# Sums of squares of an RMS norm folded to 64 partitions, with one product with ones in place of two

**Trace summary.** One profiled execution on the slowest core, in us unless ns is written; L12 is line 12 of the kernel. 1 busy time (PEld: TensorE's weight loads), 2 busy tenths in 40 slices (PEclk: granted clock), 3 DMA queues, 4 the chain that ended last, 5 costly groups with the idle time before them and its releaser, 6 DMA issues.

```text
span 4931.8 us, 70116 instructions; the slowest of 8 cores (4915.2 to 4931.8 us)
## 1 busy us (share of the span) xinstructions
PE 4779.1 (97%) x23944; PEld 2234.2 (45%) x23944; DVE 2346.8 (48%) x3831; ACT 1510.2 (31%) x2376; POOL 561.1 (11%) x609
## 2 busy tenths in 40 slices
PE   7999999999999999999995799999999999999998
PEld 2444444444444444555542344444444444444443
DVE  3333333332244444656666556655656565244444
ACT  2222223222121113444443243433344333111111
POOL 1000000000000002334334111111111110000000
PEclk9999999999999999999997899999999999999999
DMA  8141211112469553444333644444444443634553
GB/s 167 71 120 56 73 55 72 73 56 72 155 242 253 203 220 140 139 154 144 139 125 80 138 135 137 116 136 128 132 119 130 140 120 97 172 142 190 186 200 127
DMA packets 192301, 660.26 MB, mean 134 GB/s; under 512 B 19408, under 2 KB 50512, under 8 KB 163152
## 3 DMA queue, kind: packets, MB, share of 16 engines
q1 hardware_dynamic: 180432, 614.73, 36.4%
q0 software_dynamic: 11520, 41.06, 5.3%
HBM read 408.42 MB, written 288.36 MB: 141 GB/s over the span
## 4 chain that ended last, share of the span: by engine, by line
PE 91%; DMA 3%; DVE 3%; issue 2%; ACT 1%; POOL 0%; DVEq 0%; SPq 0%; ACTq 0%; POOLq 0%
PE bank L253 90%; DMA HT<-arena 2%; DVE arena L238 1%; PE bank L256 1%; DMA arena<-HT 1%; DVE arena L241 1%; ACT arena L235 1%; ACT L235 0%; DVE arena L247 0%; DVE arena L574 0%; DMA arena<-x 0%; POOL sst L238 0%; POOL arena L238 0%; DMA arena<-FB 0%; DVEq L118 0%
## 5 line engine op out<-in xcount | busy, mean ns | idle before, releaser
L253 PE MATMUL bank<-arena 128*128 128x512 bf16 (+1 forms) x23048 | 4728.3, 367 | 62.0 <-DVE arena L238 45.6
L253 PEld LDWEIGHTS bank<-arena 128*128 128x128 bf16 x23048 | 2168.8, 98 | 2525.6 <-issue 114.4
L238 DVE TENSOR_TENSOR arena<-bank,arena 128x512 bf16<-128x512 f32 (+1 forms) x896 | 618.3, 690 | 1282.0 <-PE bank L253 1074.6
L235 ACT ACTIVATE arena<-bank 128x512 bf16<-128x512 f32 (+1 forms) x1056 | 623.5, 595 | 1718.3 <-PE bank L253 1593.4
L235 ACT ACTIVATE arena<-arena 128x512 f32<-128x512 f32 (+1 forms) x1085 | 662.3, 625 | 1483.2 <-DVE arena L241 913.5
L238 DVE TENSOR_TENSOR arena<-arena 128x512 f32<-128x512 f32 (+2 forms) x592 | 402.5, 680 | 248.9 <-ACT arena L235 234.5
L241 DVE SCALAR_TENSOR_TENSOR arena<-bank,arena 128x512 f32<-128x512 f32 x256 | 177.0, 692 | 618.1 <-PE bank L253 575.6
L241 DVE SCALAR_TENSOR_TENSOR arena<-arena,nwt 128x512 bf16<-128x512 f32 (+1 forms) x512 | 363.0, 746 | 14.9 <-ACT arena L235 14.9
L238 POOL TENSOR_TENSOR arena<-arena 128x512 bf16<-128x512 f32 (+7 forms) x234 | 286.7, 1231 | 416.1 <-ACT arena L235 196.8
L235 ACT ACT_TABLE_LOAD x162 | 207.8, 1283 | 95.4 <-PE bank L253 84.3
L241 DVE SCALAR_TENSOR_TENSOR arena<-arena 128x8 bf16<-128x8 f32 (+2 forms) x252 | 153.1, 628 | 114.7 <-ACT arena L235 101.1
(11 more groups left out here) (25 smaller groups left out, 372.2 us busy)
## 6 DMA issues: line engine op xcount, KB each, us to landing
HT<-arena SPq DMA_DIRECT2D x352, 256.0 KB, 2.0
arena<-HT SPq DMA_DIRECT2D x64, 1408.0 KB, 12.3
H<-arena SPq DMA_DIRECT2D x32, 2048.0 KB, 7.3
arena<-H SPq DMA_DIRECT2D x31, 2048.0 KB, 9.5
arena<-x SPq DMA_DIRECT2D x30, 2048.0 KB, 9.2
out<-arena SPq DMA_DIRECT2D x15, 2048.0 KB, 7.4
U<-arena SPq DMA_DIRECT2D x16, 1024.0 KB, 4.8
arena<-U SPq DMA_DIRECT2D x16, 1024.0 KB, 5.0
```

The lines of the kernel that those rows point to most:

```text
L235: P.add("act", lambda e: e.activation(out=out, in_=in_, func=func, **kw), r=r, w=w)
L238: P.add(eng, lambda e: e.tensor_tensor(out=out, in0=in0, in1=in1, op=op), r=r, w=w)
L253: P.add("pe", lambda e: e.matmul(out, lhsT=lhsT, rhs=rhs, start=start, stop=stop), r=r, w=w)
```

**Timings so far.**

| | before |
|---|---|
| time, median of 3 runs | 4938.86 us (4932.75 to 5211.59) |
| profiled execution, its own time | 4933.68 us |
| its span, slowest core | 4931.8 us |
| TensorE products busy | 4779.1 us (97%), 23944 instructions |
| VectorE busy | 2346.8 us (48%), 3831 instructions |
| ScalarE busy | 1510.2 us (31%) |
| products with ones | 128, mean 390 ns |
| TensorE waits for the casts and copies of line 247 | 37.3 us in 6 waits (longest 21.6 us) |

**Task.**

```python
h = x
h = h + 0.5 * swiglu(rmsnorm(h, norm_ffn1), w_gate1, w_up1, w_down1)   # hidden width 2816
u = rmsnorm(h, norm_mix)
proj = u @ w_in
y_pool, y_hgrn = pool_mixer(...), hgrn2_bidirectional(...)            # recurrence both ways
h = h + concat([y_pool, y_hgrn]) @ w_out
h = h + 0.5 * swiglu(rmsnorm(h, norm_ffn2), w_gate2, w_up2, w_down2)
out = rmsnorm(h, norm_final)

def rmsnorm(x, w):
    return x * rsqrt(mean(x * x, axis=-1) + 1e-6) * w
```

**Modification.**

`hilo` copies the upper 64 partitions of ACC to the lower half of RS, adds them to the lower 64 of ACC, casts that sum to bf16 into the lower 64 partitions of HI, and writes the difference into the upper 64 partitions of HI. `pe` multiplies HI alone with the ones. In C, for all blocks but the first one computed, `pe`, `rs` and `out` come one slot later.

```diff
         def hilo(self):
-            cp(self.HI.ap, self.ACC.ap, self.ACC.pg(), self.HI.pg())
-            tt(self.LO.ap, self.ACC.ap, self.HI.ap, ALU.subtract, self.ACC.pg() + self.HI.pg(), self.LO.pg())
+            A, R, W = self.ACC, self.RS, self.HI
+            cp(R.ap[0:64], A.ap[64:128], A.pg(), R.pg())
+            tt(A.ap[0:64], A.ap[0:64], R.ap[0:64], ALU.add, A.pg() + R.pg(), A.pg())
+            cp(W.ap[0:64], A.ap[0:64], A.pg(), W.pg())
+            tt(W.ap[64:128], A.ap[0:64], W.ap[0:64], ALU.subtract, A.pg() + W.pg(), W.pg())
 
         def pe(self):
             b = banks[self.bank]
-            mm(b[:, :], ones[:], self.HI.ap, True, False, self.HI.pg() + [("ones",)], BK(self.bank))
-            mm(b[:, :], ones[:], self.LO.ap, False, True, self.LO.pg() + [("ones",)], BK(self.bank))
+            mm(b[:, :], ones[:], self.HI.ap, True, True, self.HI.pg() + [("ones",)], BK(self.bank))
...
             put(o + 28, nm.hilo)
-            put(o + 29, nm.pe)
+            e = 30 if i > 0 else 29
+            put(o + e, nm.pe)
             put(o + 29, lambda: sp(H2_d[b], H.ap, H.pg(), [("dram", "H2", b)], ("c", "h2s")))
-            put(o + 30, nm.rs)
+            put(o + e + 1, nm.rs)
             for k in range(8):
-                put(o + 31 + k // 2, lambda k=k: nm.out(H, u, k))
+                put(o + e + 2 + k // 2, lambda k=k: nm.out(H, u, k))
```

**Outcome.** Run time went up by 0.82%.

| | before | after |
|---|---|---|
| time, undisturbed executions | 4932.75 and 4938.86 us | 4975.16, 4976.30 and 4977.56 us |
| ratio after to before, 95% interval | | 1.0082 (1.0053 to 1.0111) |
| profiled execution, its own time | 4933.68 us | 4977.56 us |
| span, slowest core (core 4 in both) | 4931.8 us | 4975.8 us |

The change costs 0.8%, some 40 us. Ratios here leave out executions in which the cores of one die ran at a lower clock, so plain medians of all executions are not used.

What follows compares the result with a forecast made beforehand. The prediction took the product engine, TensorE, busy for 97% of the span, to bound the kernel. Down-stage loss 11, mixing-stage gain 6 and uncovered norms 7 summed to 12 us slower: 4949 us, range 4930 to 4964.

Steps and rivals of the forecast that it cites:

- moved one slot later: Mixing and second gate/up stage (C): product waits about 0.2 us, gaining about 0.4 us in each of 15 blocks, 6 us.
- 0.37 us lost a block: Down stages (B, D): TensorE waits 0.59 us for the longer VectorE chain, saves 0.22; 30 covered blocks lose 11 us.
- bare ends: Stage ends, among some six places where nothing covers the norm: the whole 1.33 us added at each, up to 8 us altogether.
- The assumption on 64 partitions: VectorE operations of the fold: 64 partitions take as long as 128, since the free size stays 512; chain about 2.70 us.
- the strongest way to a faster kernel: Half-partition operations hand over so much sooner that no covered block waits; 14 us and 4 us more kept, about 4925 us.
- its covered blocks: First gate/up stage (A): 0.19 us of waiting against 0.22 us saved, nothing over 13 blocks.
- the other bare places: Uncovered norms at starts, pairing and stage ends: 1.33 us added at each, part swallowed by DMA waits at the starts.

**Why the prediction was wrong.**

The main cause: the change bought 0.2 us of TensorE time for each norm with 1.3 us more of dependent VectorE work (the fold: copy and add ahead of cast and subtraction), and TensorE came to wait for VectorE in all four stages with norms. In B and D (the down stages) it waits at the product itself. In C (backward recurrence and second gate/up), where the norm was moved one slot later to cover the fold, it waits at transpositions farther on. In A (first gate/up) it waits at the first three norms, which nothing covers. In the medians of the cores B and D lost 17.4 us, C 15 us and A 9.7 us, of 46 us in all; on the slowest core 21 us, 18 us and 0.8 us, of 44 us. With the fold left out of B and D alone their blocks went from 38.87 back to 38.42 us; with the slot shift alone, and no fold, a block of C already took 98.1 us, about what it took with the whole change, against 96.83 us before.

- **C, the step that failed.** The prediction said that the norm "moved one slot later" would wait about 0.2 us and gain 0.4 us a block, 6 us in all. It followed the product only. The product did as forecast; but Ln and Exp, which follow it on ScalarE, were moved along, behind the next slot's Silu, which waits for TensorE (3.46 us in one block). The outputs of the norm, on VectorE, came later, ran beside GpSimd's products of the queries, and were stretched (four took 3.74 us instead of 2.73 us); the keys of the recurrence that follow them on VectorE came so late that the transpositions of the keys held TensorE up, 17.4 us in all on the slowest core against 0.4 us before. Instead of 0.4 us gained, 1.0 to 1.7 us were lost in a block. Moving the product alone, with Ln in its old place, brought a block to 97.0 us; so did leaving the late Ln and making GpSimd wait until the keys were written. With the fold and nothing moved, the product waited 1.85 us and a block took 98.25 us. In no arrangement that was run did the fold win time in C: 97.0 us was the best, against 96.83 us.
- **B and D, right but small.** The forecast was a wait of 0.59 us against 0.22 us saved, 0.37 us lost a block. Measured were 0.45 us: the chain took 2.78 us, not 2.70. The uncovered norms at the ends of B and D cost 1.1 and 1.4 us net, as forecast (1.3 us). Two blocks of B in which VectorE also casts two products of weights out of PSUM lost 1.0 us each, which the forecast did not look at. Forecast for B and D were 11 us and some 3 us of the bare ends; 17.4 us came.
- **The assumption on 64 partitions held.** Copy and cast took 0.42 us and the additions 0.68 us, as on 128; the strongest way to a faster kernel, that half the partitions hand over sooner, was shut by that.
- **A, a term that was too small.** Nothing was forecast for its covered blocks, and they lost 0.06 us each, two of them 0.4 us. For its three bare norms the forecast had 1.3 us each. The stage lost 9.7 us in the median of the cores. The fold is the cause: in the five kernels that have it in A the median last norm of A came at 1158.0 to 1160.0 us, in the two without it (the kernel before, and the slot shift alone) at 1149.6 and 1149.7 us, one profiled execution each. At the second and third norm TensorE waited 3.5 and 3.6 us, where it had waited 1.7 and 1.8 us; and on all eight cores its granted clock then fell from 1.0 to 0.5 (1.2 GHz) for 3.4 to 6.8 us, with products started 0.43 us apart instead of 0.22 us. In the kernel before no core's clock fell at these two norms; with the slot shift alone it fell at the third on five cores. The slowest core hides this loss: the kernel before reached its last norm of A there at 1157.8 us, latest of its cores, and its clock had fallen there at 56.4 and 97.3 us.

The time, 4976.30 us in the median of the three undisturbed executions, lies 12 us above the range (4930 to 4964 us) and 27 us above the forecast of 4949 us. The forecast was built of a loss of 12 us. By its terms, in the medians of the cores: C lost 15 us where 6 us were to be gained, B and D with their ends lost 17.4 us in place of 14, and A and the other bare places 13.7 us in place of 4. So C's step is 21 of the 34 us that are missing by the medians, which count A's loss in full, and A with the other bare places is 10.

**What to carry to other kernels.**

A product of 0.22 us is not worth a longer chain in front of it unless the chain has that much slack where the product stands: compare the time from the chain's first operation to the consumer's turn (here 2.11 us) with the new chain (2.78 us) at each place where the helper is used, the few bare ones at the starts of stages included. When an operation is moved to a later slot, follow everything that is moved with it through each engine's program order: what it now stands behind, and what on a shared engine stands behind it. An operation of another engine that starts at the same time can be as much a part of the path as a dependency.

**What the runs showed of the hardware that was not expected.**

VectorE operations with two operands in SBUF took 0.74 us (an output of the norm) and 0.68 us (a key) alone, and up to 1.76 us beside a GpSimd product of two SBUF tiles, in the change and in the kernel with the shift alone; with GpSimd's products moved behind them they took 0.74 and 0.68 us again. In the trace before, a VectorE addition with one operand in PSUM, at 3241.16 us, took 0.69 us while GpSimd's products ran. The Trainium skill, page "SBUF — State Buffer", section "Who interferes with whom", says that a VectorE instruction with two SBUF inputs contends with a GpSimd instruction that reads SBUF, and that one with at most one SBUF input, outside the 2-port modes, does not; these traces agree with both.

It was not always VectorE that paid. In the kernel before, the last outputs and the keys of most blocks met GpSimd's products too and kept 0.75 us and 0.68 to 0.92 us; there 12 of GpSimd's products took about 1.8 to 2.1 us, where each took 1.26 us when they were moved behind the keys. What decides which of the two is lengthened was not tried.
